# Group norm on two buffer sets, a five-step preparation, and norms and weights loaded sooner

## The chip, the cores and the metric

The kernel runs on all 8 cores of one Trainium2 chip. Each core works on its own half of one batch row and shares nothing with the others. A time is the device time in microseconds of the slowest core. Engines: TensorE (PE, its weight loads PEld), VectorE (DVE), ScalarE (ACT), GpSimd (POOL), SyncE (SP, which here only issues DMAs).

## The reference

Two layers; each computes

```
h = rms_norm(x, pre_w);  za, zb, zc, zd, gate = split(h @ w_in)
ya = rwkv7_mixer(token_shift(za, mu), ...)      # decay, in-context rate, delta-rule state, group norm
yb = swa_sink_attention(zb, sinks)              # window 128
yc = pool_mixer(zc, ...);  yd = spatial_gating(zd, ...)
x  = x + rms_norm(concat(ya, yb, yc, yd) * silu(gate) @ w_out, post_w)
```

x is 4 x 2048 x 2048 in float32. In rwkv7_mixer the keys are normalised by their length per head (`kk / max(sqrt(sum(kk*kk)), 1e-12)`), the decay is accumulated over time, and the result y is normalised per head of 64 (`(y - mu) * rsqrt(var + eps)`), scaled, and gets a bonus term before it is multiplied by the gate.

## The kernel before, in words

A core computes 1024 output tokens and, ahead of them, the 1024 tokens that its recurrence needs. Tokens go in tiles of 512 through **units** (layer, tile, full): UNITS has 8, of which 3 and 5 are light (only what the recurrent state needs). A unit's projections are cut into weight groups X, A0 to A3, GA, GB, GC, Q, C, GD, VD, U and, for the output projection, O0 to O3; a group has 3 or 4 **chunks** of 16 matmuls of 512 columns. The output projection of a full unit runs inside the next full unit, between its A3 and its GA (PEND names the unit whose output is still to come). Chunks use two PSUM banks in turn, and ScalarE and VectorE evict each (`act_ck`, `dve_ck`): a chunk can't start before the one two back is evicted. Everything else uses a ring of three PSUM banks (`take`, `emptied`).

The order of all work is one list, SCHED, written by `schedule()` in **slots**: a slot is half a chunk. Items are put at slots, and each engine walks the same list and does its own part of each item (`act_pp`, `dve_pp`, ...), in order, waiting on semaphores. Items that matter here:

- `na`, `nb`, `nt`: norm of one x tile of 128 rows. na squares (ACT, line 760), DVE adds eps, POOL takes the power; nb writes the scaled bf16 tile xn (line 770); nt transposes on PE (line 514) and DVE writes hT. One xn and, after unit 0, one xt buffer. SP loads tile 0 of a unit at na, and tile i + 1 at nb of tile i, after xn of tile i is written (`x_load`, line 1393).
- `pp`, the preparation of one of four head pairs p, before in four steps k. PE makes the two low-rank products (lines 565, 566) and at k = 1 the key norm (line 570) of ACT's square (line 863); ACT does tanh (858, 860), two exponentials (867, 869), Ln and Exp (871, 873) and a line (874); DVE does scan and maximum (1005, 1007), four products (1011 to 1018) and the last two (1024, 1025), of which the last is `("end", u, p)`; POOL does three (1271, 1274, 1285). All use tp[0] to tp[3], of which there is one set, so the next pair's tanh waits for the end of this one.
- `rp`, `rs`, `rw`, `ru`, `rh`: the recurrence, in four blocks of 13 slots; it starts after the last pair's end.
- `gn`: group norm of one pair in four steps: mean on PE, yc on DVE (1074), square on ACT (901), variance on PE (679), Ln and Exp (905, 907), two products on DVE (1077, 1079), sum on POOL (1298), last product (1083), `("y", u, p)`.
- `fo`: post-norm and residual on DVE (line 1180), tile by half tile, each with an `xr` load (`res_load`) and a store by SP.

Weights have two buffers. At a group's last chunk SP issues the load of the group after the next (`w_load`, line 1362). In unit 0 POOL issues the loads itself, from float32 (`first_load`, line 1207), and SP stores eight groups to scratch; the other groups are converted from HBM to HBM by POOL's DMAs (`cast`, line 1191) at the chunks that CAST_IN names, up to unit 4. The post-norm weights come in four pieces of 512 columns, spread over 128 partitions (`load_pw`, line 1435), into two buffers `pw` that DVE's eviction of an O chunk (line 994) needs. They lie in the same memory as `rs`, `bon` and `yc` of the group norm, as does `xr`.

## Time and profile before

| | |
|---|---|
| Median of 2 runs | 2598.16 us (2585.06 to 2611.26) |
| The profiled execution | 2608.35 us |
| Its span, slowest core (2) | 2606.5 us (cores: 2564.5 to 2606.5) |
| Granted TensorE clock, by core | 0.898 to 0.910 |
| PE busy | 1952.4 us, 75% |
| DVE, ACT, POOL busy | 1180.8, 974.5, 414.3 us |
| Chain that ended last | PE 42%, DMA 20%, issue 12%, ACT 11%, DVE 11% |

A row of the timeline gives the start in us, the duration, the engine and line, the operation, what it writes and reads, and in brackets the engine's idle time before it with what ended it. A wait for several semaphores is put down to the last. Rows are of core 2, the slowest.

### The profile page before, as it was taken

The page shows a single profiled execution, that of the slowest core. Times are in us where ns is not written, and L with a number is a line of the kernel's source. Part 1 is how long each engine was busy: PE and PEld are TensorE (multiplying, and loading weights), DVE is VectorE, ACT ScalarE, POOL GpSimd, SP SyncE. Part 2 cuts the span into 40 slices and gives each one's busy share as a digit, 9 for nine tenths or more (in the row PEclk, how much of TensorE's full clock was granted, in tenths as well). Part 3 has the DMA queues.
Part 4 walks back from the last instruction along what each step waited for, and adds up shares of the span by engine and source line. Part 5 has one row for each costly group of instructions (what it writes and reads, how often), then busy time and mean ns, then how long its engine had stood idle before and what let it go on. Part 6 is the DMA issues. An engine that isn't in the chain of part 4 may idle for free.

```text
span 2606.5 us, 55627 instructions; the slowest of 8 cores (2564.5 to 2606.5 us)
## 1 busy us (share of the span) xinstructions
PE 1952.4 (75%) x21868; PEld 987.0 (38%) x22208; DVE 1180.8 (45%) x1934; ACT 974.5 (37%) x1639; POOL 414.3 (16%) x686
## 2 busy tenths in 40 slices
PE   3788766586877786676779767857887997888892
PEld 2244432243433343333344234524443453344341
DVE  1444534344353553253434446555445574554432
ACT  3424434222353421264522434355234455422420
POOL 1302122000222100211200112121011212200210
PEclk9899888788998998898989889877998998999996
DMA  8886678768557667535467753233244332345243
GB/s 196 207 176 115 122 133 163 126 174 190 153 148 149 161 164 175 165 110 182 130 163 160 205 146 119 78 126 114 107 155 161 140 116 75 114 139 187 102 162 113
DMA packets 45327, 379.32 MB, mean 146 GB/s; under 512 B 5136, under 2 KB 5392, under 8 KB 22160
## 3 DMA queue, kind: packets, MB, share of 16 engines
q1 hardware_dynamic: 39024, 298.42, 33.6%
q0 software_dynamic: 6048, 77.34, 20.5%
q8 instruction: 180, 2.95, 0.5%
q14 instruction: 75, 0.61, 0.1%
HBM read 413.75 MB, written 91.23 MB: 194 GB/s over the span
## 4 chain that ended last, share of the span: by engine, by line
PE 42%; DMA 20%; issue 12%; ACT 11%; DVE 11%; POOL 2%; DVEq 0%; SPq 0%; ACTq 0%; POOLq 0%
PE dense L554 19%; PE dense L549 11%; PE solve L574 6%; DMA sb_xr<-x 5%; DMA sb_pw<-post_norm_w 4%; DMA sb_xt<-x 3%; PE comm L574 2%; DMA sb_wbuf<-wsc_in 2%; DMA sb_xr<-x_scratch 2%; ACT sb_xn L760 2%; DVE sb_xr L1180 1%; PE dense L551 1%; DMA sb_xt<-x_scratch 1%; DMA sb_wbuf<-w_in_p 1%; DVE sb_PR L1032 1%
## 5 line engine op out<-in xcount | busy, mean ns | idle before, releaser
L554 PE MATMUL dense<-sb_hT,sb_wbuf 128*128 128x512 bf16 (+1 forms) x4246 | 1055.1, 396 | 129.2 <-DMA sb_wbuf<-wsc_in 25.7
L554 PEld LDWEIGHTS dense<-sb_hT,sb_wbuf 128*128 128x128 bf16 x4464 | 420.6, 102 | 607.3 <-issue 227.1
L549 PE MATMUL dense<-sb_wbuf,sb_yT 128*128 128x512 bf16 x1447 | 364.2, 399 | 49.5 <-ACT sb_aob L837 23.7
L549 PEld LDWEIGHTS dense<-sb_wbuf,sb_yT 128*128 128x128 bf16 x1536 | 143.8, 101 | 207.2 <-issue 67.8
L1043 DVE TENSOR_TENSOR sb_TT<-solve,sb_TT 128x512 bf16<-128x512 f32 x160 | 110.0, 688 | 163.1 <-PE solve L574 163.0
L837 ACT ACTIVATE sb_aob<-dense 128x512 bf16<-128x512 f32 x96 | 57.3, 596 | 328.9 <-DVE sb_hT L994 328.9
L1032 DVE TENSOR_TENSOR sb_PR<-solve,sb_cb 128x512 bf16<-128x512 f32 x256 | 163.4, 681 | 28.9 <-PE solve L574 28.2
L994 DVE TENSOR_TENSOR sb_hT<-dense,sb_pw 128x512 bf16<-128x512 f32 x96 | 66.3, 691 | 229.8 <-PE dense L549 162.9
L1291 POOL TENSOR_TENSOR sb_Hf<-sb_hs,sb_sC 128x256 f32<-128x256 f32 x64 | 43.2, 674 | 673.4 <-DVE sb_hs L1057 673.4
L881 ACT CAST sb_PR<-solve 128x512 bf16<-128x512 f32 x128 | 74.9, 585 | 165.9 <-PE solve L574 165.9
L574 PE MATMUL solve<-sb_PR 64*64 64x64 bf16 x4608 | 107.4, 197 | 34.6 <-issue 19.9
L988 DVE SCALAR_TENSOR_TENSOR sb_yT<-sb_shb,dense 128x512 bf16<-128x512 f32 x96 | 65.8, 686 | 146.5 <-ACT sb_shb L808 146.4
L984 DVE SCALAR_TENSOR_TENSOR sb_rk<-dense,sb_pcol,sb_shb 128x512 f32<-128x512 f32 x56 | 42.0, 750 | 197.4 <-ACT sb_shb L806 188.9
L806 ACT ACTIVATE sb_shb<-dense,sb_pcol 128x512 f32<-128x512 f32 x96 | 65.1, 685 | 156.0 <-PE dense L554 154.6
L1180 DVE SCALAR_TENSOR_TENSOR sb_xr<-sb_hT,sb_sm,sb_xr 128x1024 f32<-128x1024 bf16 x48 | 61.5, 1282 | 123.1 <-DMA sb_xr<-x 75.7
L808 ACT ACTIVATE sb_shb<-dense 128x512 f32<-128x512 f32 x96 | 56.7, 596 | 159.2 <-PE dense L554 159.0
L574 PEld LDWEIGHTS solve<-sb_PR 64*64 64x64 bf16 x4608 | 92.9, 114 | 51.3 <-issue 51.3
L514 PE MATMUL comm<-sb_cb,sb_xn 128*128 128x128 bf16 x512 | 48.1, 249 | 81.1 <-ACT sb_xn L770 52.5
L882 ACT CAST sb_PR<-solve 128x512 bf16<-128x512 f32 x160 | 94.6, 592 | 28.8 <-PE solve L574 28.6
L574 PE MATMUL solve<-sb_TT,sb_PR 64*64 64x64 bf16 x2560 | 72.9, 198 | 40.7 <-DVE sb_TT L1043 19.3
L551 PE MATMUL dense<-sb_wbuf,sb_hT 128*128 128x512 bf16 x358 | 97.4, 414 | 2.2 <-issue 0.6
L574 PEld LDWEIGHTS solve<-sb_TT,sb_PR 64*64 64x64 bf16 x2560 | 55.6, 111 | 113.0 <-issue 113.0
(175 smaller groups left out, 2975.3 us busy)
## 6 DMA issues: line engine op xcount, KB each, us to landing
sb_wbuf<-wsc_in SPq DMA_DIRECT2D x41, 2048.0 KB, 8.6
sb_wbuf<-wsc_in SPq DMA_DIRECT2D x35, 1536.0 KB, 7.6
sb_wbuf<-wsc_out SPq DMA_DIRECT2D x24, 2048.0 KB, 8.6
wsc_in<-w_in_p POOLq DMA_DIRECT2D x13, 2048.0 KB, 23.9
sb_wbuf<-w_in_p POOLq DMA_DIRECT2D x8, 2048.0 KB, 18.9
wsc_out<-w_out_p POOLq DMA_DIRECT2D x8, 2048.0 KB, 24.5
sb_xr<-x SPq DMA_DIRECT2D x32, 512.0 KB, 7.3
x_scratch<-sb_xr SPq DMA_DIRECT2D x32, 512.0 KB, 3.9
```

The source lines that it names most:

```text
L549: mm = e.matmul(P[:, :], lhsT=yT[:, k, c * 128:(c + 1) * 128], rhs=wt[:, k, :], start=s_, stop=t_)
L551: mm = e.matmul(P[:, :], lhsT=hh[:, k, c * 128:(c + 1) * 128], rhs=wt[:, k, :], start=s_, stop=t_)
L554: mm = e.matmul(P[:, 0:m], lhsT=wt[:, k, c * 128:(c + 1) * 128], rhs=hh[:, k, 512 - m:512], start=s_, stop=t_)
L574: mm = e.matmul(P[h_, cols], lhsT=lf(h_), rhs=rf(h_), start=start, stop=stop, skip_group_check=True)
L806: e.activation(out=ringbuf(u, g, c)[:, 1:513], in_=P[:, :], func=AF.Identity, scale=pc(l, MU + ci)).then_inc(*a_ck.hit(key))
L881: e.copy(out=PR[:, :, 0:64], in_=tiles(SB[1][:, :], 8)).then_inc(*a_rw.hit(("LT", u, d, st)))
L882: e.copy(out=PR[:, :, 384:448], in_=tiles(SB[2][:, :], 8)).then_inc(*a_rw.hit(("L", u, d, st)))
L988: e.scalar_tensor_tensor(out=yT[:, GATES[g] + c, :], in0=ringbuf(u, g, c)[:, 0:512], scalar=1.0, in1=P[:, :], op0=ALU.add, op1=ALU.mult)\
L994: e.tensor_tensor(out=obuf(n)[:, c, m * 512:(m + 1) * 512], in0=P[:, :], in1=pw[:, m % 2, :], op=ALU.mult).then_inc(*v_ck.hit(key))
L1032: e.tensor_tensor(out=PR[:, (j // 2) * 4 + p, :], in0=SB[m % 3][:, :], in1=C_("mask"), op=ALU.mult).then_inc(*v_rw.hit(("rp", u, d, m)))
L1043: e.tensor_tensor(out=TT[:, :, :], in0=tiles(SB[0][:, :], 8), in1=TT[:, :, :], op=ALU.add).then_inc(*v_rw.hit(("TT", u, d, st)))
L1180: e.scalar_tensor_tensor(out=xr[:, h, :], in0=obuf(n)[:, i, h * 1024:(h + 1) * 1024], scalar=sm[:, 59:60], in1=xr[:, h, :], op0=ALU.mult, ...
```

## The change

The diff, cut to its core:

```diff
         late = u > 0 and not UNITS[u - 1][2]
-        n0, ns = (b0 - 22, 5) if late else (b0 - 30, 6)
+        n0, ns = (b0 - 22, 5) if late else (b0 - 36, 8)
+        if u == 1:
+            n0, ns = b0 - 60, 10
         if u == 0:
             n0, ns = -1, 0
+            for i in range(4):
+                put(-1, "na", u, i)
         for i in range(4):
-            put(n0 + ns * i, "na", u, i)
+            if u:
+                put(n0 + ns * i, "na", u, i)
             put(n0 + ns * i + 2 if u else -1, "nb", u, i)
...
             busy = s + (5 if late else 6)
-            for k in range(4):
-                put(s + (0, 1, 3, 4)[k], "pp", u, p, k)
-            ends.append(s + 4)
+            for k in range(5):
+                put(s + ((0, 1, 2, 3, 4) if late else (0, 1, 2, 4, 5))[k], "pp", u, p, k)
+            ends.append(s + 5)
         r0 = ends[-1] + 2
...
-                put(gs + 3 * p + k, "gn", u, p, k)
+                put(gs + 3 * p + (0, 2, 4, 5)[k], "gn", u, p, k)
...
     if it[0] == "pp":
-        return (2, 1, 0, 0)[it[3]]
+        return (2, 1, 0, 0, 0)[it[3]]
     if it[0] == "gn":
...
-        yc = sb(st, "yc", [128, 512])
-        rs_ = sb(st, "rs", [128, 512])
+        yc = sb(st, "yc", [128, 2, 512])
+        rs_ = sb(st, "rs", [128, 2, 512])
...
+            q.wait_ge(d_small, "all")
...
-        if t:
+        if u:
...
-            e.activation(out=xn[:, sl], in_=xtile(u, i)[:, sl], func=AF.Square, scale=D ** -0.5, accum_out=sm[:, o0 + h:o0 + h + 1])\
+            sq = xn[:, sl] if u else yT[:, 4 * i + 2 * h:4 * i + 2 * h + 2, :].rearrange("p a t -> p (a t)")
+            e.activation(out=sq, in_=xtile(u, i)[:, sl], func=AF.Square, scale=D ** -0.5, accum_out=sm[:, o0 + h:o0 + h + 1])\
...
+        if t:
+            q.wait_ge(p_nrm, NT[t - 1] + (1,))
...
         if k == 0:
+            q.wait_ge(v_ck, (u, "A%d" % p, 1))
+            q.wait_ge(p_pre, ("ss",) + ps_)
+            e.activation(out=sqb[:, :], in_=kS, func=AF.Square, scale=pc(l, KK + p)).then_inc(*a_pre.hit(("sq", u, p)))
             q.wait_ge(v_pre, ("end",) + ps_)
...
             e.activation(out=tp[2][:, :], in_=common(it, 1)[:, :], func=AF.Tanh, scale=0.5, bias=pc(l, A0 + p)).then_inc(*a_pre.hit(("ta", u, p), emptied(it, 1)))
-            q.wait_ge(v_ck, (u, "A%d" % p, 1))
-            q.wait_ge(p_pre, ("ss",) + ps_)
-            e.activation(out=sqb[:, :], in_=kS, func=AF.Square, scale=pc(l, KK + p)).then_inc(*a_pre.hit(("sq", u, p)))
-        elif k == 1:
+        elif k == 2:
             q.wait_ge(g_pre, ("end",) + ps_)
...
             e.activation(out=tp[1][:, :], in_=tp[1][:, :], func=AF.Exp, scale=-C0 / 2).then_inc(*a_pre.hit(("eneg", u, p)))
-            q.wait_ge(v_pre, ("max", u, p))
             e.activation(out=tp[0][:, :], in_=tp[3][:, :], func=AF.Ln).then_inc(*a_pre.hit(("ln", u, p)))
...
-            e.activation(out=gsq[:, :], in_=yc[:, :], func=AF.Square).then_inc(*a_gn.hit(("sq", u, p)))
+            e.activation(out=gsq[:, :], in_=yc[:, p % 2, :], func=AF.Square).then_inc(*a_gn.hit(("sq", u, p)))
...
-            q.wait_ge(v_gn, ("q",) + pp_)
-            e.activation(out=rs_[:, :], in_=common(it)[:, :], func=AF.Ln, bias=mhalf[:, 1:2]).then_inc(*a_gn.hit(("ln", u, p), emptied(it)))
+            q.wait_ge(v_gn, ("q", u, p - 2))
+            q.wait_ge(v_gn, ("q", PEND[u], 3))
+            e.activation(out=rs_[:, p % 2, :], in_=common(it)[:, :], func=AF.Ln, bias=mhalf[:, 1:2]).then_inc(*a_gn.hit(("ln", u, p), emptied(it)))
...
-            e.activation(out=rs_[:, :], in_=rs_[:, :], func=AF.Exp, scale=-0.5).then_inc(*a_gn.hit(("rs", u, p)))
+            e.activation(out=rs_[:, p % 2, :], in_=rs_[:, p % 2, :], func=AF.Exp, scale=-0.5).then_inc(*a_gn.hit(("rs", u, p)))
...
+
+    def dve_lo(q, e, it):
+        if it[1] == 0:
+            q.wait_ge(d_small, "all")
+            ui = C_("ui").unsqueeze(1).to_broadcast([128, L * 4, 128])
+            wv = wsT[:].rearrange("p l g i -> p (l g) i")
+            e.tensor_tensor(out=wv, in0=wv, in1=ui, op=ALU.mult).then_inc(*v_set.hit("mask"))
...
         if k == 1:
-            q.wait_ge(g_pre, ("sg1", u, p))
-            e.tensor_tensor_scan(out=tp[1][:, :], data0=C_("rm"), data1=tp[0][:, :], initial=0.0, op0=ALU.mult, op1=ALU.add).then_inc(*v_pre.hit(("cs", u, p)))
+            q.wait_ge(v_pre, ("end",) + before_pair(u, p))
             q.wait_ge(p_pre, ("ss", u, p))
...
         elif k == 2:
+            q.wait_ge(g_pre, ("sg1", u, p))
+            e.tensor_tensor_scan(out=tp[1][:, :], data0=C_("rm"), data1=tp[0][:, :], initial=0.0, op0=ALU.mult, op1=ALU.add).then_inc(*v_pre.hit(("cs", u, p)))
+        elif k == 3:
             q.wait_ge(a_pre, ("rn", u, p))
...
-            q.wait_ge(v_gn, ("y", u, p - 1))
-            e.tensor_tensor(out=tiles(yc[:, :], 8), in0=AR[:, p, :, 1, :], in1=tiles(common(it)[:, :], 8), op=ALU.subtract).then_inc(*v_gn.hit(("yc", u, p), emptied(it)))
+            q.wait_ge(v_gn, ("y", u, p - 2))
+            e.tensor_tensor(out=tiles(yc[:, p % 2, :], 8), in0=AR[:, p, :, 1, :], in1=tiles(common(it)[:, :], 8), op=ALU.subtract).then_inc(*v_gn.hit(("yc", u, p), emptied(it)))
...
-            e.scalar_tensor_tensor(out=yc[:, :], in0=yc[:, :], scalar=pc(l, LNW + p), in1=rs_[:, :], op0=ALU.mult, op1=ALU.mult).then_inc(*v_gn.hit(("q", u, p)))
+            e.scalar_tensor_tensor(out=yc[:, p % 2, :], in0=yc[:, p % 2, :], scalar=pc(l, LNW + p), in1=rs_[:, p % 2, :], op0=ALU.mult, op1=ALU.mult).then_inc(*v_gn.hit(("q", u, p)))
...
+            q.wait_ge(g_gn, (u, p - 1))
...
-            e.scalar_tensor_tensor(out=yT[:, p, :], in0=yc[:, :], scalar=pc(l, LNB + p), in1=yT[:, p, :], op0=ALU.add, op1=ALU.mult).then_inc(*v_gn.hit(("y", u, p)))
+            e.scalar_tensor_tensor(out=yT[:, p, :], in0=yc[:, p % 2, :], scalar=pc(l, LNB + p), in1=yT[:, p, :], op0=ALU.add, op1=ALU.mult).then_inc(*v_gn.hit(("y", u, p)))
...
             if (c, h) == (0, 0):
-                if m == 0:
-                    if PEND[n] is not None:
-                        q.wait_ge(v_gn, ("y", u, 3))
+                if m == 0 and n == NU:
+                    q.wait_ge(v_gn, ("y", u, 3))
                     load_pw(q, u, 0)
-                if m < 3:
+                if 0 < m < 3 or n == NU and m == 0:
                     load_pw(q, u, m + 1)
-            if (m, c, h) == (3, 0, 0):
+            if (m, c, h) == (2, 0, 0):
                 res_load(q, u, 0)
                 res_load(q, u, 1)
+        if (g, c, h) == ("A3", 1, 0) and full and PEND[n] is not None:
+            q.wait_ge(v_gn, ("y", PEND[n], 3))
+            load_pw(q, PEND[n], 0)
+            load_pw(q, PEND[n], 1)
         if (g, c, h) == ("VD", 0, 0):
...
             e.dma_start(out=sgub[:].rearrange("p g i -> p (g i)"), in_=sgub_d[l:l + 1, :].partition_broadcast(128)).then_inc(*d_sgub.hit(u))

```

**Norms.** In unit 0 the squares of all four tiles come first, written to parts of yT instead of xn, and then the four normalising passes; the wait for the previous tile's transposes moves from na to nb. In unit 1 the norms begin 60 slots before the unit, ten apart (before: 30, six apart); in units 2, 3, 5 and 7, 36 slots before, eight apart. Units 4 and 6 follow a light unit and keep 22 and five.

**Preparation.** Five steps. ACT's square is the first thing in a pair; DVE's maximum comes at k = 1, its scan and ACT's exponentials at k = 2, the four products at k = 3, the last two at k = 4; steps at slots 0, 1, 2, 4, 5 (after a light unit 0 to 4), before 0, 1, 3, 4. The distance between pairs stays six (five); the recurrence starts one slot later.

**Group norm.** yc and rs have two sets, used in turn, and the steps of a pair stand at slots 0, 2, 4, 5 instead of 0 to 3, pairs still three apart, so that neighbours overlap.

**Loads.** SP asks for the first two pieces of the post-norm weights at the second chunk of A3, after a wait for the pending unit's last `("y", ..., 3)`; before, at the first chunk of O0. In the last output stage they stay. The first two residual loads move from O3 to O2. The wait for the small weights (`d_small`) moves from every start to the first preparation and to a mask product on DVE at `lo` of unit 0.

## Rows read from the trace of the kernel before

**Rows 1.** Stretches: us, busy us by engine, PEclk, DMA share, GB/s.

```profile
0.00:560.00 560.00, 384.54 (x4076) 192.67 (x4139) 226.33 (x362) 204.19 (x329) 99.47 (x174) 0.89 0.79 154
...
560.00:2606.00 2046.00, 1567.83 (x17792) 794.28 (x18069) 954.48 (x1573) 770.35 (x1310) 314.82 (x512) 0.90 0.48 143
```

**Rows 2.** PE's waits over the span: total us, times, longest us.

```profile
PE comm L570 <- ACT sb_sqb L863: 97.0, 30, 17.7
...
PE comm L679 <- ACT sb_gsq L901: 33.9, 16, 7.6
```

**Rows 3.** Line 1373 (first x loads), then timeline: start, us, what.

```profile
L1373 SPq DMA_DIRECT2D sb_rk<-x x2: 552/814/1077, 4.4 to 5.5; - x2
...
DMA to landing us min/median/max: 11.8/23.0/28.9
...
25.95 1.06 ACT L760 ACTIVATE sb_xn<-sb_xs 128x1024 bf16<-128x1024 f32 x1 [1.25 <-PE comm L514]
...
42.89 2.19 ACT L770 ACTIVATE sb_xn<-sb_rk,sb_sm 128x1024 bf16<-128x1024 f32 x2 [1.19 <-POOL sb_sm L1232]
...
48.19 4.04 PE L554 MATMUL dense<-sb_hT,sb_wbuf 128*128 128x512 bf16 x9 [1.95 <-DVE sb_hT L957]
```

**Rows 4.** Timeline, ACT and PE around the third tile of unit 1's norms.

```profile
286.03 1.06 ACT L760 ACTIVATE sb_xn<-sb_xt 128x1024 bf16<-128x1024 f32 x1 [11.77 <-DMA sb_xt<-x]
...
291.62 0.32 PE L574 MATMUL solve<-sb_AR,sb_Bt 64*64 64x128 bf16 x2 [13.07 <-DVE sb_PR L1032]
```

**Rows 5.** Timeline, SP and PE in the output stage of unit 1.

```profile
416.62 17.77 SPq L1362 DMA_DIRECT2D sb_wbuf<-wsc_out  x2
...
434.49 2.08 SPq L1435 DMA_DIRECT2D sb_pw<-post_norm_w  x2
...
482.10 0.33 SPq L1362 DMA_DIRECT2D sb_wbuf<-wsc_out  x1
...
471.63 4.00 PE L549 MATMUL dense<-sb_wbuf,sb_yT 128*128 128x512 bf16 x9 [23.69 <-ACT sb_aob L837]
...
517.58 3.19 PE L549 MATMUL dense<-sb_wbuf,sb_yT 128*128 128x512 bf16 x7 [7.78 <-DMA sb_wbuf<-wsc_out]
```

**Rows 6.** Timeline, SP and PE at the output stage of unit 4.

```profile
1318.45 15.36 SPq L1362 DMA_DIRECT2D sb_wbuf<-wsc_out  x2
...
1345.48 0.74 PE L574 MATMUL solve<-sb_PR 64*64 64x64 bf16 x20 [6.11 <-issue]
...
1357.76 0.64 PE L574 MATMUL solve<-sb_TT,sb_PR 64*64 64x64 bf16 x16 [8.02 <-ACT sb_PR L882]
```

**Rows 7.** Timeline, SP and ACT before the first tile of unit 3.

```profile
1048.63 17.17 SPq L1362 DMA_DIRECT2D sb_wbuf<-wsc_in  x2
...
1089.42 1.06 ACT L760 ACTIVATE sb_xn<-sb_xt 128x1024 bf16<-128x1024 f32 x1 [16.90 <-DMA sb_xt<-x_scratch]
```

**Rows 8.** Timeline, all engines, one pair of unit 2's preparation.

```profile
847.62 0.68 DVE L1025 TENSOR_TENSOR sb_Kt<-sb_tp 128x512 bf16<-128x512 f32 x1
...
848.43 1.28 ACT L858 ACT_TABLE_LOAD   x1 [3.92 <-DVE sb_Kt L1025]
...
850.88 0.72 ACT L863 ACTIVATE sb_sqb<-sb_rk,sb_pcol 128x512 bf16<-128x512 f32 x1
...
851.75 0.38 PE L570 MATMUL comm<-sb_sqb,sb_cb 128*128 128x512 bf16 x1 [4.14 <-ACT sb_sqb L863]
...
851.96 8.54 PE L554 MATMUL dense<-sb_hT,sb_wbuf 128*128 128x512 bf16 x31
...
852.28 0.75 DVE L984 SCALAR_TENSOR_TENSOR sb_rk<-dense,sb_pcol,sb_shb 128x512 f32<-128x512 f32 x1 [3.32 <-ACT sb_shb L806]
...
852.95 1.22 DVE L1005 TENSOR_TENSOR_SCAN sb_tp<-sb_cb,sb_tp 128x512 f32<-128x512 bf16 x1
...
854.08 0.67 DVE L1007 TENSOR_SCALAR sb_tp<-comm 128x512 f32<-128x512 f32 x1
...
865.08 0.68 DVE L1025 TENSOR_TENSOR sb_Kt<-sb_tp 128x512 bf16<-128x512 f32 x1
```

More of the change, by code:

```diff
@@ L499, in pe_prog @@
         q.wait_ge(d_cst, "cb")
-        q.wait_ge(d_small, "all")
         q.wait_ge(v_set, "all")
@@ L729, in pe_sg @@
         q.wait_ge(v_sg, ("vn", u, 3))
+        q.wait_ge(v_set, "mask")
         for i in range(4):
@@ L930, in dve_prog @@
         q.wait_ge(a_set, "es")
-        e.tensor_scalar(out=es[:, :], in0=es[:, :], scalar1=2.0, scalar2=None, op0=ALU.mult).then_inc(*v_set.hit("es2"))
-        q.wait_ge(d_small, "all")
-        ui = C_("ui").unsqueeze(1).to_broadcast([128, L * 4, 128])
-        wv = wsT[:].rearrange("p l g i -> p (l g) i")
-        e.tensor_tensor(out=wv, in0=wv, in1=ui, op=ALU.mult).then_inc(*v_set.hit("all"))
+        e.tensor_scalar(out=es[:, :], in0=es[:, :], scalar1=2.0, scalar2=None, op0=ALU.mult).then_inc(*v_set.hit("es2", "all"))
         q.wait_ge(v_set, "all")
@@ L1018, in dve_pp @@
             e.scalar_tensor_tensor(out=Bt[:, p, :], in0=tp[0][:, :], scalar=-0.5, in1=tp[2][:, :], op0=ALU.mult, op1=ALU.mult).then_inc(*v_pre.hit(("B", u, p)))
-        elif k == 3:
+        elif k == 4:
             q.wait_ge(g_pre, ("kf", u, p))
@@ L1271, in pool_pp @@
             e.tensor_scalar(out=tp[0][:, :], in0=tp[0][:, :], scalar1=1.0, scalar2=1.0, op0=ALU.add, op1=ALU.mult).then_inc(*g_pre.hit(("sg1", u, p)))
-        elif k == 2:
+        elif k == 3:
             q.wait_ge(a_pre, ("km", u, p))
@@ L1297, in pool_gn @@
             q.wait_ge(v_gn, ("bon", u, p))
-            e.tensor_tensor(out=yc[:, :], in0=yc[:, :], in1=bon[:, :], op=ALU.add).then_inc(*g_gn.hit((u, p)))
+            e.tensor_tensor(out=yc[:, p % 2, :], in0=yc[:, p % 2, :], in1=bon[:, :], op=ALU.add).then_inc(*g_gn.hit((u, p)))
     def pool_ac(q, e, it):
```

2 lines of the change are left out of this document (1 added, 1 removed).

## The prediction

> **What bounds the kernel now.** I read the page's busy shares first, then TensorE's waits, then the stretches with their DMA share, and last the timelines around the longest waits. TensorE is busy for 384.5 us of the first 560 and for 1567.8 us of the rest [rows 1], so about 654 us of the 2606.5 us span are idle; no other engine is busy for half of it. The idle time is made of hundreds of short waits and a few long ones. The largest group of short ones, 97.0 us in 30 pieces, is the key norm's matmul (line 570) waiting for ScalarE's square; the group norm's variance matmul (line 679) adds 33.9 us [rows 2]. The long ones are transfers: until 560 us the DMA engines are busy for 0.79 of the time, after it for 0.48 [rows 1]. So two questions decide: what does a transfer that is issued sooner gain while the DMA engines are nearly full, and does TensorE's wait for the square set the pace of a pair, or only stand in the shadow of something longer?
>
> **The change, part by part.** One slot below is half a dense chunk.
>
> *First unit's norms.* Before, each tile runs alone. Now all four pairs of squares go first, so the first normalising pass waits for the last x tile. The last two are issued at 4.4 and 5.5 us and the slowest load there takes 28.9 us [rows 3]: landed at 33.9 (33.3 to 34.4). Squares take 2.2 us (two of 1.06 with their reads), so normalising starts at 36.1. With one xn buffer a tile then costs 2.19 us of ScalarE and 1.25 us of waiting for the transposes, 3.44 us [rows 3]; the fourth starts at 46.4, and from there to the first dense matmul it is 48.19 - 42.89 = 5.3 us [rows 3], so 51.7 us. That is **+3.5 us**: the early start (the small weights are no longer waited for) is lost to the tile that lands last. Ends: -6 if that tile lands with the others, +5.
>
> *Second unit's norms* start 30 slots sooner, ten slots apart. Four x loads of 1 MB move into the time of the first unit's weight loads, ahead of SP's stores to scratch of GB and GC, which POOL's next first loads wait for; POOL's power steps also stand ahead of those loads and of casts. Now ScalarE waits 11.77 us for the third tile and TensorE 13.07 us behind it [rows 4]. With eight slots between a tile's normalising and the next tile's squares, most of it is covered: **-12 us** (0 to -13).
>
> *Other norms.* In units 2, 3, 5 and 7 the first tile moves six slots sooner. In unit 3 its load is issued behind the weights of C, 17.2 us after those of Q, and ScalarE waits 16.90 us [rows 7]. It will be issued behind Q's weights instead, 17 us sooner, while ScalarE asks some 12 us sooner: **-5 us** (0 to -15). Units 4 and 6 keep their places.
>
> *Post-norm weights.* SP now asks for the first two pieces at the second chunk of A3. SP runs ahead, so they leave as soon as A2's end has let O0's weights go. In unit 1 that is 416.9 instead of 434.49 us [rows 5]. TensorE's 23.69 us of waiting ended when they landed. Without it O0 would end at 482.1 - 23.7 = 458.4. But O1's weights leave at 434.1, and O2's needed 517.58 - 482.10 = 35.5 us to land [rows 5]; at that rate O1's land at 469.6. The start of O1 moves from 482.1 to 469.6, 12.5 us, not 23.7. O2's weights are then issued at 458 and land before they are asked for, which takes the 7.78 us too. **-20 us** (0 to -31). In unit 4 the step is 15.4 us sooner, with waits of 6.11 and 8.02 us behind it [rows 6]: **-14 us** (-8 to -16). Elsewhere nothing long is covered. The price is a new wait of SP for the last group-norm row: queued behind it are the same two loads and O1's weights. Only in unit 7 is that row written close by, one slot after SP's place and three before O0; there it may cost 0 to 5 us, taken as 0 because SP needs O1's weights out only at slot 684. The two residual loads one group sooner meet no wait I find in front of the first residual step: 0.
>
> The trace shows 256 KB taking tens of microseconds beside the weight loads and casts [rows 1, 5], which is why I don't take the whole 23.7 us. The Trainium skill (DMA: Bandwidth & Descriptors, "Issuing engines are not separate DMA queues") says that transfers issued by any engine run on the same 16 DMA engines and interleave. By that rule alone a load issued sooner only takes its share from the others, and the gains before 560 us would be nothing; the rival B below prices this.
>
> *Group norm.* Two sets of yc and rs, and the variance matmul two slots behind the mean instead of one. TensorE's waits there are 33.9 us in 16 pieces [rows 2]. A half chunk between them covers the short ones, but attention and norms share the stretch, and ScalarE and VectorE still answer in order: half, **-17 us** (0 to -34).
>
> *The preparation.* Follow one pair [rows 8]. Kt ends; ScalarE loads a table (1.28 us) and does two tanh; then the square (720 ns, 0.61 us to its successor); then the eviction; VectorE evicts at 852.28, scans at 852.95, takes the maximum at 854.08; the next Kt starts at 865.08. Period: 865.08 - 847.62 = 17.46 us. TensorE has 4.14 us to spare in it. So the wait for the square is not the pace: the pace is the round through ScalarE, VectorE and back, as tp[0..3] exist once. In the new order the square leaves the round (-0.6 us), but the maximum now stands in front of the scan (+0.67), and the third eviction between B and Kt (+0.75): some 18.25 us. A square that needed a table of its own would add 1.28 us, now in the shadow. TensorE's 97 us thus turn into waits for dense banks, not into time. Twelve pairs (units 1, 2 and 7) run at this pace: +9.6 us; the recurrence starts one slot later in each unit, so TensorE has a half chunk more done by then, 2.2 us (31 matmuls take 8.54 us [rows 8]; a half chunk is 8), three times: -6.6. Net **+3 us** (-50 to +60).
>
> **Sum**: 3.5 - 12 - 20 - 14 - 5 - 17 + 3 = -61.5. A quarter of the gains before 560 us (32 us) I expect back, as weights and casts close up: +8. **-53 us** (rounded) against the profiled execution's 2608.35 us, or 2555. That execution stood 10.2 us above the median of the two runs shown, so **2545 us**, 2.0% faster. About 2% is what a measurement of this kernel can tell from no change; 2% is 2546, so my forecast sits on the border.
>
> **Rivals.**
> *B, the transfers give it back.* For: 0.79 DMA share until 560 us, and four casts are written into the output stage of unit 1 (CAST_IN). Against: 0.21 of that time is free, and x loads move away from it. Then -12 and -20 are lost: -53 + 24 = -29, 2569 us.
> *C, the square was the pace.* If the round through the engines gives way once TensorE isn't held (evictions finding their chunk done), most of 97.0 us goes: another -45 us, 2500 us. Against it, every link of the 17.46 us round is closed without the square.
> *D, the round gets longer: slower than before.* Place: each of 32 pairs, where evictions, fo and group norm steps now stand between the first and the last step of a pair, and pairs of the light units meet them at slots one to six later. Price: each microsecond is 32 us. At 0.8 us it is in my sum for twelve pairs; from 19.4 us per pair it eats the 53 us, and from 21 us (+3.5 us x 32 = 112) it ends at 2657, slower by 2%.
> *E, the early loads aren't early*, as SP stands in an older wait at A3: the pieces leave as before; -53 + 26 = 2571 us.
>
> **How the numbers follow.** Forecast 0.55, of which 0.32 lie below 2546 and 0.23 above; its own range is 2520 to 2572. B with E 0.18, C 0.18, D 0.09, of which 0.04 beyond 2%. Faster 0.32 + 0.18 = 0.50; within 2% 0.23 + 0.18 + 0.05 = 0.46; slower 0.04. The range 2497 to 2590 takes in the main of C at its lower end and the mild part of D at its upper.
>
> **What would show it.** In the profile after: the first dense matmul near 51.7 us (start); no wait of ScalarE over 5 us for unit 1's x tiles; the first pw load at about 17 us before O1's weights and no wait for it over 5 us, but a wait of about 10 us for O1's weights in unit 1; waits of line 679 under 20 us; waits of line 570 nearly gone while dense matmuls wait that much more for VectorE's evictions, and the tables of two pairs in unit 2 about 18.2 us apart. I am wrong if that distance is well under 17.4 us (C) or over 19 us (D), or if the O stage of unit 1 is as long as before (B).

## The result, and the profile after

| | before | after |
|---|---|---|
| Median | 2594.06 us (10 runs) | 2521.35 us (11 runs) |
| Ratio, 95% interval | | 0.971 (0.968 to 0.975): faster |
| The profiled execution | 2608.35 us | 2507.03 us |
| Spans of the cores | 2564.5 to 2606.5 | 2479.2 to 2505.5 |

In some executions of either kernel the cores of one die, or of both, are granted a clearly lower clock and take longer; the ratios compare the others. The forecast was 2545 us (own range 2520 to 2572), with -53 us for the whole; 2.9% of the 2598.16 us shown are 75 us, and between the two profiled executions it is 101 us. The direction held; the range held with 1 us to spare at its lower end; the size fell short. Most of what is missing lies in two terms, the group norm and the norms. The preparation, the largest edit, gave nothing inside the whole: the changed kernel with the old preparation measured faster.

The busy row of the page after:

```profile
PE 1960.8 (78%) x22208; PEld 976.5 (39%) x22208; DVE 1171.6 (47%) x1934; ACT 978.4 (39%) x1643; POOL 423.3 (17%) x686
```

TensorE's waits on the slowest core (1), columns as in [rows 2]:

```profile
PE comm L518 <- ACT sb_xn L779: 66.4, 7, 38.7
PE solve L579 <- DVE sb_TT L1057: 48.8, 12, 18.4
PE dense L558 <- DVE sb_yT L1000: 47.8, 11, 19.9
PE dense L558 <- DVE sb_rk L996: 42.3, 16, 4.5
...
PE comm L684 <- ACT sb_gsq L909: 12.2, 3, 8.8
PE comm L575 <- ACT sb_sqb L866: 11.4, 5, 4.1
```

The busy times of the two pages (1960.8 and 1952.4 us) can't be compared: the page of the kernel before holds 21868 matmuls, 340 short of the 22208 of the page after, so its busy time is too small. With all records, core 1 before reads (columns: us, then busy us of PE, PEld, DVE, ACT and POOL, PEclk, DMA share, GB/s):

```profile
0.00:2610.00 2610.00, 1990.60 (x22208) 984.02 (x22208) 1179.06 (x1934) 974.23 (x1639) 414.83 (x686) 0.91 0.53 145
```

Over the six cores that have all records in both kernels, TensorE's busy time fell from 1991.4 to 1960.3 us while the span fell from 2583.8 to 2495.5 us. So some 31 of 88 us are busy time, and the rest is waiting. (The idle time ahead of the prediction, 654 us, is too large for the same reason: on core 3 before, with all records, it is 604 us.) The last two rows answer [rows 2]: the square's 97.0 us are 11.4, the group norm's 33.9 are 12.2. The first row is mostly the start (38.7 us in one piece). The three rows below it are waits for VectorE, which evicts the dense banks (L1000, L996) and feeds the solver (L1057).

The start, core 2, answering [rows 3]:

```profile
37.54 1.06 ACT L767 ACTIVATE sb_yT<-sb_rk 128x1024 bf16<-128x1024 f32 x1 [0.85 <-DMA sb_rk<-x]
...
39.63 2.17 ACT L779 ACTIVATE sb_xn<-sb_xt,sb_sm 128x1024 bf16<-128x1024 f32 x2
...
49.94 2.19 ACT L779 ACTIVATE sb_xn<-sb_rk,sb_sm 128x1024 bf16<-128x1024 f32 x2 [1.25 <-PE comm L518]
...
55.23 2.34 PE L558 MATMUL dense<-sb_hT,sb_wbuf 128*128 128x512 bf16 x5 [1.95 <-DVE sb_hT L969]
```

The last tile's squares begin at 37.54, the four scalings follow 3.44 us apart, and the first dense matmul is at 55.2 us, 7.0 later than before.

The output stage of unit 1, answering [rows 5] (SP's issues, then TensorE):

```profile
400.44 0.85 SPq L1453 DMA_DIRECT2D sb_pw<-post_norm_w  x2
418.20 24.09 SPq L1377 DMA_DIRECT2D sb_wbuf<-wsc_out  x2
...
451.11 1.01 PE L553 MATMUL dense<-sb_wbuf,sb_yT 128*128 128x512 bf16 x2 [8.69 <-DMA sb_wbuf<-wsc_out]
...
497.92 0.69 DVE L1006 TENSOR_TENSOR sb_hT<-dense,sb_pw 128x512 bf16<-128x512 f32 x1 [13.96 <-DMA sb_pw<-post_norm_w]
...
499.09 0.42 PE L579 MATMUL comm<-sb_Wb,sb_TT 64*64 64x64 bf16 x8 [10.28 <-DVE sb_Wb L1062]
```

The first two pieces of the post-norm weights are there in time, and the 23.69 us of [rows 5] are gone. Two waits are left: 8.69 us for O1's weights, and 10.28 us behind VectorE, which itself waits 13.96 us for a later piece of the post-norm weights (12.6 to 16.2 us on four cores). From the end of A3 to the end of O3 the stage takes 126.2 us, mean of eight cores, where it took 132.4.

One pair of unit 2's preparation, answering [rows 8] line by line in the new order:

```profile
788.15 0.68 DVE L1039 TENSOR_TENSOR sb_Kt<-sb_tp 128x512 bf16<-128x512 f32 x1
788.96 1.28 ACT L870 ACT_TABLE_LOAD   x1 [5.27 <-DVE sb_Kt L1039]
...
792.87 0.68 DVE L1018 TENSOR_SCALAR sb_tp<-comm 128x512 f32<-128x512 f32 x1
793.47 1.22 DVE L1022 TENSOR_TENSOR_SCAN sb_tp<-sb_cb,sb_tp 128x512 f32<-128x512 bf16 x1
...
801.07 0.72 ACT L866 ACTIVATE sb_sqb<-sb_rk,sb_pcol 128x512 bf16<-128x512 f32 x1 [0.43 <-DVE sb_rk L996]
801.56 3.19 PE L558 MATMUL dense<-sb_hT,sb_wbuf 128*128 128x512 bf16 x7 [4.85 <-DVE sb_rk L996]
...
806.25 0.68 DVE L1039 TENSOR_TENSOR sb_Kt<-sb_tp 128x512 bf16<-128x512 f32 x1
```

The maximum stands ahead of the scan, the next pair's square comes 5 us before this pair's end, and from end to end it is 806.25 - 788.15 = 18.10 us, where it was 17.46. TensorE's wait is now for a dense bank.

### The profile page after: what moved, and what is told of

It reads as the page before. It is cut to its first block, busy times and chain, and to the rows that moved or that the text cites. A ratio compares the mean times of both kernels' runs of the same rounds, so it can differ in the third digit from the quotient of the medians.

```text
span 2505.5 us, 56054 instructions; the slowest of 8 cores (2479.2 to 2505.5 us)
## 1 busy us (share of the span) xinstructions
PE 1960.8 (78%) x22208; PEld 976.5 (39%) x22208; DVE 1171.6 (47%) x1934; ACT 978.4 (39%) x1643; POOL 423.3 (17%) x686
## 4 chain that ended last, share of the span: by engine, by line
PE 51%; DMA 16%; ACT 12%; issue 9%; DVE 9%; POOL 2%; another core or an unknown queue 1%; SPq 0%; DVEq 0%; ACTq 0%; POOLq 0%
PE dense L558 23%; PE dense L553 12%; PE solve L579 7%; DMA sb_xr<-x 5%; PE comm L579 3%; DMA sb_wbuf<-wsc_in 2%; PE dense L555 2%; DMA sb_wbuf<-w_in_p 2%; DMA sb_xt<-x 1%; DMA sb_xt<-x_scratch 1%; DMA sb_wbuf<-wsc_out 1%; DMA sb_xr<-x_scratch 1%; DVE sb_xr L1195 1%; DMA sb_rk<-x 1%; ACT L879 1%
## 5 line engine op out<-in xcount | busy, mean ns | idle before, releaser
L558 PE MATMUL dense<-sb_hT,sb_wbuf 128*128 128x512 bf16 (+1 forms) x4464 | 1081.4, 391 | 157.8 <-DVE sb_yT L1000 47.8
L558 PEld LDWEIGHTS dense<-sb_hT,sb_wbuf 128*128 128x128 bf16 x4464 | 415.3, 101 | 658.6 <-issue 266.5
L553 PE MATMUL dense<-sb_wbuf,sb_yT 128*128 128x512 bf16 x1536 | 379.7, 397 | 43.0 <-issue 11.2
L1057 DVE TENSOR_TENSOR sb_TT<-solve,sb_TT 128x512 bf16<-128x512 f32 x160 | 110.0, 687 | 150.9 <-PE solve L579 150.6
L889 ACT CAST sb_PR<-solve 128x512 bf16<-128x512 f32 x128 | 74.9, 585 | 167.8 <-PE solve L579 167.6
L996 DVE SCALAR_TENSOR_TENSOR sb_rk<-dense,sb_pcol,sb_shb 128x512 f32<-128x512 f32 x56 | 42.0, 750 | 199.1 <-ACT sb_shb L815 197.1
L1000 DVE SCALAR_TENSOR_TENSOR sb_yT<-sb_shb,dense 128x512 bf16<-128x512 f32 x96 | 65.9, 686 | 143.3 <-ACT sb_shb L817 142.9
L579 PEld LDWEIGHTS solve<-sb_TT,sb_PR 64*64 64x64 bf16 x2560 | 55.1, 110 | 126.5 <-issue 126.2
L555 PE MATMUL dense<-sb_wbuf,sb_hT 128*128 128x512 bf16 x384 | 96.8, 398 | 0.0
## 6 DMA issues: line engine op xcount, KB each, us to landing
sb_wbuf<-wsc_in SPq DMA_DIRECT2D x41, 2048.0 KB, 10.3
```

The source lines that it names most:

```text
L553: mm = e.matmul(P[:, :], lhsT=yT[:, k, c * 128:(c + 1) * 128], rhs=wt[:, k, :], start=s_, stop=t_)
L555: mm = e.matmul(P[:, :], lhsT=hh[:, k, c * 128:(c + 1) * 128], rhs=wt[:, k, :], start=s_, stop=t_)
L558: mm = e.matmul(P[:, 0:m], lhsT=wt[:, k, c * 128:(c + 1) * 128], rhs=hh[:, k, 512 - m:512], start=s_, stop=t_)
L579: mm = e.matmul(P[h_, cols], lhsT=lf(h_), rhs=rf(h_), start=start, stop=stop, skip_group_check=True)
L889: e.copy(out=PR[:, :, 0:64], in_=tiles(SB[1][:, :], 8)).then_inc(*a_rw.hit(("LT", u, d, st)))
L1000: e.scalar_tensor_tensor(out=yT[:, GATES[g] + c, :], in0=ringbuf(u, g, c)[:, 0:512], scalar=1.0, in1=P[:, :], op0=ALU.add, op1=ALU.mult)\
```

## The experiments

**How they are read.** Beside the ratio I use the **mean core**: the mean span of a die's four cores, over all runs and dies whose mean granted clock is at least 0.898. The slowest of eight cores decides a run's time and scatters by tens of microseconds; the mean core is known to 2 to 4 us (the errors take the two dies of an execution as independent). Differences are against the kernel before in the same set of runs (2576.0, 2577.2, 2575.7 and 2560.5 us). A table at the end of this section has all of them. I also read, in one execution each, when SP issues each group's weight load, as a mean over cores 0, 2, 3 and 6: that says at which stage time is won. Two executions of kernels that take equal time can differ by 15 us at a stage there, so only steps of several microseconds within a stage are used.

One rival runs through all of these comparisons: the granted clock. Among the cores of one kernel, on the dies counted above, 0.010 less granted clock goes with 30 us more (slope over all runs, correlation -0.7). The kernels differ in it too: 0.906 to 0.909 in the kernel before, 0.913 in the changed one, 0.917 and 0.918 in those with the four-step preparation. An estimate from that slope: 0.005 of clock go with some 15 us. Whether the clock makes the time, or waits make both, no run here decides.

### The parts alone, on the kernel before

**Preparation alone.**

```diff
-            for k in range(4):
-                put(s + (0, 1, 3, 4)[k], "pp", u, p, k)
-            ends.append(s + 4)
+            for k in range(5):
+                put(s + ((0, 1, 2, 3, 4) if late else (0, 1, 2, 4, 5))[k], "pp", u, p, k)
+            ends.append(s + 5)
 # and the key square, the maximum and the scan at their new steps
```

> The kernel before with the five-step preparation alone (key square first, scan moved to its own step, other slots). Theory 1 (the pace of a pair is the round through ACT, DVE and POOL; the square was only where TensorE stood when the round came due): the waits of the ones matmul for the key square fall from 97.0 us to below 15 us, waits of dense matmuls for an emptied bank take their place, the distance between two pairs' tanh in unit 2 goes from 17.46 to about 18.1 us, and the time is 5 to 20 us longer than before (ratio 1.002 to 1.008). Rival 2 (the square was the pace): the distance falls below 17 us and the time is 40 us or more shorter (ratio 0.985 or less).

Measured: ratio 0.9937 (0.990 to 0.997), mean core -9.0 us. The pair distance in unit 2 is 18.09 us, as theory 1 had it, so the square was not the pace, and the waits for the key square fell to 12.4 us on core 2, as theory 1 also had it. But the kernel is a little faster, not 5 to 20 us slower. The gain doesn't lie where pairs run at their own pace, and the waits for the group norm's square grew (33.1 to 37.3 us over the eight cores before, 53.1 to 57.0 here). On the slowest core (5):

```profile
PE comm L514 <- ACT sb_xn L770: 56.9, 6, 24.5
PE comm L679 <- ACT sb_gsq L900: 56.7, 15, 10.9
```

**Post-norm weights alone.**

```diff
+        if (g, c, h) == ("A3", 1, 0) and full and PEND[n] is not None:
+            q.wait_ge(v_gn, ("y", PEND[n], 3))
+            load_pw(q, PEND[n], 0)
+            load_pw(q, PEND[n], 1)
```

> The kernel before with the post-norm weights of a pending unit loaded ahead of its output weights, and nothing else. Theory 1 (the loads were late for want of an earlier place on SP's queue): the waits for these weights in unit 1 (416 to 518 us) and in unit 4 (1318 to 1358 us) go, 20 to 30 us of the time with them (ratio 0.988 to 0.992). Rival (the transfers share the DMA engines with the weights already on their way, so the earlier load makes those late in turn): less than 10 us (ratio above 0.996), with a new wait for the output weights of 10 us or more.

Measured: 0.989 (0.982 to 0.997), mean core -31.6 us. Theory 1, with part of the rival inside it. By the weight loads the gain in unit 1 is 26 us at the end of O0 and 8 at the end of O1 (on core 2, 1), for O1's weights are then late (core 2, which was already 15.8 us ahead of the kernel before at the end of A3):

```profile
467.25 3.19 PE L549 MATMUL dense<-sb_wbuf,sb_yT 128*128 128x512 bf16 x7 [25.65 <-DMA sb_wbuf<-wsc_out]
```

The prediction had O1 starting at 469.6 in place of 482.1; on core 3 it is 481.32. Unit 4's output stage gives another 12 us, unit 6's some 5.

**Norms alone.**

```diff
-        n0, ns = (b0 - 22, 5) if late else (b0 - 30, 6)
+        n0, ns = (b0 - 22, 5) if late else (b0 - 36, 8)
+        if u == 1:
+            n0, ns = b0 - 60, 10
```

> The kernel before with the norms of units 1 to 7 begun sooner (36 slots ahead and 8 a tile, in unit 1 60 ahead and 10 a tile), and nothing else. Theory 1: the waits of ScalarE for a unit's x tiles no longer reach TensorE; 15 to 30 us are gained (ratio 0.988 to 0.994), about 10 of them by the end of unit 1's first stages and about 10 in unit 3's. Rival: norms begun sooner only wait sooner, and hold ScalarE's queue meanwhile: within 5 us of before (ratio 0.998 to 1.002).

Measured: 0.9931 (0.988 to 0.998), mean core -27.3 us. Theory 1 in the sum, not in its places: the largest step, 14 us, lies between the ends of Q and U of unit 2, where unit 3's first x tiles are normed; 8 lie between Q and U of unit 1 and another 7 between Q and VD of unit 4, at the norms of units 2 and 5; by the end of unit 1's first stages it is 2 to 5, where 10 were expected. There the wait of [rows 4] is gone, but one for the first tile has come in its place:

```profile
154.14 1.06 ACT L762 ACTIVATE sb_xn<-sb_xt 128x1024 bf16<-128x1024 f32 x1 [10.82 <-DMA sb_xt<-x]
...
158.35 0.31 PE L576 MATMUL solve<-sb_AR,sb_Bt 64*64 64x128 bf16 x2 [9.41 <-DVE sb_PR L1034]
```

**Group norm alone.**

```diff
-                put(gs + 3 * p + k, "gn", u, p, k)
+                put(gs + 3 * p + (0, 2, 4, 5)[k], "gn", u, p, k)
...
-        yc = sb(st, "yc", [128, 512])
-        rs_ = sb(st, "rs", [128, 512])
+        yc = sb(st, "yc", [128, 2, 512])
+        rs_ = sb(st, "rs", [128, 2, 512])
...
-            q.wait_ge(v_gn, ("y", u, p - 1))
+            q.wait_ge(v_gn, ("y", u, p - 2))
```

> The kernel before with the group norm on two sets of buffers and at its new slots, and nothing else. Theory 1: the ones matmul's waits for the group norm's square fall from 33.9 us to about 12 us, and 15 to 30 us of the time go (ratio 0.988 to 0.994). Rival: these waits only move to the next matmul that needs the group norm's result or an emptied bank, and the time stays within 5 us (ratio 0.998 to 1.002).

Measured: 0.9824 (0.975 to 0.990), mean core -40.7 us: outside theory 1's 15 to 30, and more than TensorE had ever waited at that line (33.9 us; 7.4 to 8.1 are left). The rows point at one that I hadn't read. ScalarE's waits for the group norm's difference yc, before, and with this part alone:

```profile
core 2 of [0, 1, 2, 3, 4, 5, 6, 7], span 2606.5 us
...
ACT sb_gsq L901 <- DVE sb_yc L1074: 74.9, 24, 7.6
```

```profile
core 2 of [0, 1, 2, 3, 4, 5, 6, 7], span 2541.9 us
...
ACT sb_gsq L901 <- DVE sb_yc L1075: 25.2, 13, 6.6
```

Between two pairs of the group norm, in the kernel before, all three engines stand still in turn (timeline, core 2, in unit 5's preparation):

```profile
1718.20 0.63 ACT L907 ACTIVATE sb_rs<-sb_rs 128x512 f32<-128x512 f32 x1
...
1718.93 0.75 DVE L1077 SCALAR_TENSOR_TENSOR sb_yc<-sb_yc,sb_pcol,sb_rs 128x512 f32<-128x512 f32 x1 [7.71 <-ACT sb_rs L907]
...
1726.60 0.74 DVE L1083 SCALAR_TENSOR_TENSOR sb_yT<-sb_yc,sb_pcol,sb_yT 128x512 bf16<-128x512 f32 x1
1727.44 0.69 DVE L1074 TENSOR_TENSOR sb_yc<-sb_AR,comm 128x512 f32<-128x512 bf16 x1
...
1728.22 0.63 ACT L901 ACTIVATE sb_gsq<-sb_yc 128x512 bf16<-128x512 f32 x1 [7.25 <-DVE sb_yc L1074]
...
1728.99 0.58 PE L679 MATMUL comm<-sb_gsq,sb_cb 128*128 128x512 bf16 x1 [6.12 <-ACT sb_gsq L901]
...
1733.79 1.28 ACT L858 ACT_TABLE_LOAD   x1
```

VectorE stands 7.71 us before the product with rs, while work for the preparation is queued behind it. That work then runs ahead of the next yc, so ScalarE stands 7.25 us at the square, with its evictions and the next tanh (1733.79) queued behind. From tanh to tanh, unit 5's pairs, 27.8 and 29.3 us apart before, are 21.9 and 21.8 apart with this part alone. The Trainium skill states the rule that makes it so (PSUM — Partial Sum Buffer, "Engine vs sequencer instructions"): the queues of ScalarE, VectorE and GpSimd are strict FIFO. The rows agree.

**Group norm, second set of buffers only.** As the run before, but at the old slots:

```diff
-                put(gs + 3 * p + (0, 2, 4, 5)[k], "gn", u, p, k)
+                put(gs + 3 * p + k, "gn", u, p, k)
```

> The kernel before with the group norm's second set of buffers and its waits, but at its old slots. With both, the mean core gained 41 us, where the ones matmul had waited 33.9 us in all; ScalarE had waited 74.9 us for the group norm's difference, and 25.2 us were left. Theory 1 (the second set of buffers lets ScalarE go on, and what was held up is the work queued behind the waiting square on ScalarE): 25 to 40 us faster than before (ratio 0.984 to 0.990), ScalarE's waits at this line below 40 us. Rival (what helped is that the steps of a pair stand further apart, at slots 0, 2, 4, 5 in place of 0, 1, 2, 3): below 12 us (ratio above 0.995), these waits above 60 us.

Measured: 0.9988 (0.995 to 1.003), mean core -0.6 us. Theory 1 falls, the rival holds:

```profile
core 2 of [0, 1, 2, 3, 4, 5, 6, 7], span 2581.6 us
...
ACT sb_gsq L901 <- DVE sb_yc L1075: 72.0, 23, 7.4
```

A free buffer doesn't help as long as each engine comes to the step in the same order. All of the gain comes with the wider slots. The slots can't be had without the second set (a pair's yc is then written before the last one's is used up), so slots alone weren't tried.

### The preparation inside the changed kernel

**Four-step preparation.** The changed kernel with the first diff of this section undone.

> The changed kernel with the old four-step preparation (square in the same step as the tanhs, scan without a step of its own), all else as changed. The single parts together gave more than the whole (0.6 + 1.1 + 0.7 + 1.8% against 2.9%). Theory 1 (prep and group norm help each other: with the new preparation alone the waits for the group norm's square rose from 33.9 to 56.7 us, with both parts they are 12.2): this is 10 to 30 us slower than the changed kernel (ratio to before 0.975 to 0.983), and the waits for the key square are back at about 100 us. Rival 2 (the preparation is the part that gives nothing beside the others, since a pair still takes 18.1 us against 17.46): equal to the changed kernel or up to 15 us faster (ratio 0.965 to 0.972).

Measured: 0.964 (0.960 to 0.968), median 2509.42 us, mean core -96.8 us; no other kernel run is faster. Theory 1 of this run falls, rival 2 holds: the changed kernel without its new preparation measured **faster** than with it (ratio 0.964 against 0.971), although the waits for the square are all back (core 2):

```profile
PE comm L575 <- ACT sb_sqb L872: 102.0, 30, 12.1
```

**The square ahead, nothing else.** As the last, and:

```diff
         if k == 0:
+            q.wait_ge(v_ck, (u, "A%d" % p, 1))
+            q.wait_ge(p_pre, ("ss",) + ps_)
+            e.activation(out=sqb[:, :], in_=kS, func=AF.Square, scale=pc(l, KK + p)).then_inc(*a_pre.hit(("sq", u, p)))
             q.wait_ge(v_pre, ("end",) + ps_)
# and gone from behind the two tanhs
```

> As the run before, but the key square is issued ahead of the two tanhs within the old first step; the scan stays where it was. If the pair's round through ACT, DVE and POOL is the pace, the distance between two pairs in unit 2 is 17.5 us less what the tanhs held the square up only if the square was on the round: theory 1 says 16.8 to 17.5 us and the time within 5 us of the four-step kernel or up to 10 us faster than it; rival 2 (the place of the square made the whole difference) says that it takes all that the five-step preparation gained over the four-step one.

Measured: 0.9716 (0.966 to 0.977), mean core -85.3 us. The pair distance is 16.84 us, the 17.45 of the four-step kernel less exactly the 0.61 that the square took on ScalarE:

```profile
791.18 0.68 DVE L1038 TENSOR_TENSOR sb_Kt<-sb_tp 128x512 bf16<-128x512 f32 x1
...
803.51 0.72 ACT L866 ACTIVATE sb_sqb<-sb_rk,sb_pcol 128x512 bf16<-128x512 f32 x1 [0.43 <-DVE sb_rk L997]
808.02 0.68 DVE L1038 TENSOR_TENSOR sb_Kt<-sb_tp 128x512 bf16<-128x512 f32 x1
```

So the round through the engines is the pace. The five-step pair's 18.10 us are 16.84 plus 1.26: 0.60 for the maximum ahead of the scan, 0.66 for an eviction that stands before the last two products. But a pace 0.6 us faster bought nothing. Theory 1 had the time within 5 us of the four-step kernel or faster; this one is 11 us (±4) slower by the mean core (the intervals of the ratios overlap a little). It isn't the pair's distance. A place can be named: unit 2's output stage, from the end of A3 to the end of O3. In the seven kernels with the square ahead it takes 93.6 to 99.1 us, mean of eight cores in one execution each, and in the seven others 87.2 to 91.2. On core 2, in this kernel and then in the four-step one (columns as above):

```profile
816.70:914.20 97.50, 78.50 (x1044) 39.81 (x1061) 45.28 (x66) 31.93 (x69) 11.51 (x14) 0.93 0.65 157
```

```profile
822.50:910.00 87.50, 75.55 (x1043) 39.22 (x1060) 43.87 (x65) 29.62 (x64) 9.93 (x13) 0.98 0.68 163
```

The granted clock is lower there, 0.93 against 0.98. TensorE's busy time is 3 us longer and its idle time 7. What starts the idle time I haven't traced.

**Pipelined start.** The changed kernel, and in unit 0:

```diff
-            for i in range(4):
-                put(-1, "na", u, i)
+            put(-1, "na", u, 0)
+            for i in range(4):
+                if i < 3:
+                    put(-1, "na", u, i + 1)
+                put(-1, "nb", u, i)
+                for h in range(2):
+                    put(-1, "nt", u, i, h)
```

> The changed kernel with the norms of unit 0 in a software pipeline (the squares of the next tile ahead of the scaling and the transposes of this one, in place of all four squares first). The first dense matmul moves from 55.2 us to 45 to 50 us, and all that follows in unit 0 with it: 5 to 9 us faster than the changed kernel if nothing gives it back; 0 if the arrival of unit 0's weights, which share the DMA engines with the x tiles, is the bound from there on.

Measured: 0.9667 (0.961 to 0.973), mean core -87.7 us. The first dense matmul is 7.7 us earlier (core 2):

```profile
47.55 2.76 PE L563 MATMUL dense<-sb_hT,sb_wbuf 128*128 128x512 bf16 x6 [1.95 <-DVE sb_hT L974]
```

In the profiled execution 5 us of it are there at unit 0's end and 12 at the last stages; over the runs it can't be told from nothing.

**Both.** The pipelined start with the square ahead.

> The changed kernel with the pipelined norms of unit 0 and the four-step preparation with the key square ahead of the tanhs. If the gains of the two runs before add up: their sum against the changed kernel, 5 to 20 us faster (ratio to before 0.963 to 0.969). If the five-step preparation was what helped: slower than the changed kernel with the pipelined start alone, by as much as the run with the square moved is slower than the changed kernel.

Measured: 0.9682 (0.963 to 0.973), mean core -95.3 us, 10 (±5) more than without the start. The first expectation holds, the second falls: it is not slower than the changed kernel with the new start.

**Four-step preparation and pipelined start.**

> The changed kernel with the four-step preparation of before and the norms of unit 0 in a software pipeline. If the two gains add up (12 us by the mean core for the preparation, 3 to 10 for the start): 15 to 22 us faster than the changed kernel, ratio to before 0.955 to 0.962. If the pipelined start is lost later, as the four-step kernel with the moved square lost its shorter rounds: the ratio of the four-step kernel, 0.964.

Measured: 0.9659 (0.960 to 0.972), mean core -96.1 us: no more than the four-step kernel without it: the second expectation holds. With the run before it, the start stays between 0 and 10 us. With the new start in both, the square ahead costs 1 us (-95.3 against -96.1) where it cost 11 without it, so the size of that cost is not settled either.

### What turns the preparation's sign

**Preparation and group norm.** Both diffs on the kernel before.

> The kernel before with the five-step preparation and the new group norm together, nothing else. By the mean core the preparation alone gave 9 us, the group norm alone 41, and within the changed kernel the preparation costs 12. Theory 1 (alone it gains only where the group norm's square holds ScalarE up beside a pair, and the new group norm takes that wait away by itself): both together 25 to 35 us faster than before, less than the group norm alone (ratio 0.986 to 0.990). Rival (the two add up, and it is the norms or the weights that turn the preparation's sign): 45 to 55 us faster (ratio 0.979 to 0.983).

Measured: 0.9834 (0.979 to 0.988), mean core -36.4 us, where the two alone add up to -49.7. By the mean core that is just outside theory 1's band (25 to 35) and 9 short of the rival's least; by the ratio it lies between the two bands, at the rival's edge. The two don't add up (by 13 us, ±5), but against the group norm alone the preparation costs only 4 (±4).

**Preparation and norms.**

> The kernel before with the five-step preparation and the norms of units 1 to 7 begun sooner, nothing else. By the mean core the preparation alone gave 9 us, the norms alone 27; preparation and group norm together gave 36 where they should have given 50, so that beside the group norm the preparation costs about 4, and beside all parts it costs 12. Theory 1 (the rest of that cost comes beside the norms: their squares and scalings stand in ScalarE's queue among the five steps of a pair): 15 to 28 us faster than before by the mean core, no more than the norms alone (ratio 0.990 to 0.995). Rival (the two add up, and the norms have no part in it): 33 to 40 us faster (ratio 0.984 to 0.988).

Measured: 0.9837 (0.977 to 0.990), mean core -36.1 us, where the two alone add up to -36.3. The rival holds: no part of the norms in it shows.

| Kernel | ratio | mean core, us | ± |
|---|---|---|---|
| preparation | 0.9937 | -9.0 | 2.4 |
| weights | 0.9890 | -31.6 | 3.7 |
| norms | 0.9931 | -27.3 | 3.7 |
| group norm | 0.9824 | -40.7 | 3.0 |
| its buffers only | 0.9988 | -0.6 | 2.9 |
| group norm + preparation | 0.9834 | -36.4 | 2.9 |
| norms + preparation | 0.9837 | -36.1 | 3.2 |
| all, four-step preparation | 0.9640 | -96.8 | 2.7 |
| all, square ahead | 0.9716 | -85.3 | 3.8 |
| all, five steps, new start | 0.9667 | -87.7 | 4.0 |
| all, square ahead, new start | 0.9682 | -95.3 | 3.9 |
| all, four steps, new start | 0.9659 | -96.1 | 4.2 |

(± is one standard error. The changed kernel itself has 2492.2 us; against the 2576.0 of another set it is some -84, and the kernel before itself differs by up to 17 us between sets.)

Weights, norms and group norm alone add up to -99.6 us, and together, in the four-step kernel, they give -96.8 (the change's start and its earlier residual loads, neither of them run alone, are in it): these three are additive as far as this shows, the sum being known to some 8 us. The preparation gives 9 (±2) alone and costs 4 (±4) beside the new group norm. Inside the whole it costs 9 (±4) against the five-step kernel with the new start, where the start differs too, and 12 against the changed kernel, from another set. That the sign turns rests on these figures together; none is far beyond its error.

**A wait that came in place of the square** is in ScalarE's rows: its wait for the scan, over the span, is 52.5 to 55.8 us on four cores before, 81.0 to 84.6 with the preparation alone, 88.6 to 91.5 in the changed kernel, and 54.4 to 60.0 in the four-step one; the longest single wait goes from 7.0 to 19.1 us. That longest one, in the changed kernel:

```profile
1419.10 0.39 PE L570 MATMUL comm<-sb_lora,sb_wua_s 64*128 64x512 bf16 x1
...
1429.98 1.28 DVE L1195 SCALAR_TENSOR_TENSOR sb_xr<-sb_hT,sb_sm,sb_xr 128x1024 f32<-128x1024 bf16 x1 [13.53 <-DMA sb_xr<-x]
1431.18 1.22 DVE L1022 TENSOR_TENSOR_SCAN sb_tp<-sb_cb,sb_tp 128x512 f32<-128x512 bf16 x1
...
1432.49 0.63 ACT L876 ACTIVATE sb_eb<-sb_tp 128x512 f32<-128x512 f32 x1 [17.89 <-DVE sb_tp L1022]
...
1440.06 3.57 PE L558 MATMUL dense<-sb_hT,sb_wbuf 128*128 128x512 bf16 x8 [20.58 <-DVE sb_yT L1000]
```

VectorE waits 13.53 us for a residual load at the post-norm step (`fo`), the scan is queued behind it, ScalarE's exponentials wait for the scan with an eviction behind them, and TensorE waits 20.58 us for that eviction. With the scan in the tanhs' step it is out before. The four-step kernel has its own wait for a residual load there, 10.85 us, after its scan, and TensorE's is 12.10 us, at the square; the distance between the two pairs' last products there is 30.9 us against 28.2.

This row doesn't explain the cost by itself. The preparation alone has the same wait (longest 16.6 to 17.7 us) and is 9 us faster than before; the kernel with only the square ahead has no such wait over 5.9 us and is as slow as the changed one.

## Why the prediction was right or wrong, point by point

- **Start, +3.5**: the kind was right, the size not; the first dense matmul moved by +7.0. The term that failed is the landing of the last tile: 33.9 taken from the slowest load before, 37.5 after. The rest of the chain (2.2 us of squares, 3.44 us a tile, 5.3 to the first matmul) came out to 0.1 us.
- **Norms, -12 and -5**: -27.3 with these edits alone, and both terms failed in size. Unit 1's gave 2 to 5 by itself, since the wait moved from the third tile to the first (10.82 us). In the whole, four cores have no such wait above 5 us, and VD of unit 0 ends 8.5 us sooner though the start is 7 later. It isn't the later start that gives the load its time: the four-step kernel has that start and still waits 5.5 to 10.3 us on three of the four cores, and the run with preparation and norms has the old start and no wait above 5. So it goes with the new preparation. Unit 3's -5 is 14. ScalarE still waits 12.29 us for that tile on core 2 (16.90 in [rows 7]); with the norms alone its wait falls from 15.3 to 8.1 us over four cores, so my reason, the wait getting shorter, explains some 7 of the 14, and the rest I haven't traced. In the changed kernel:

```profile
1041.54 1.06 ACT L767 ACTIVATE sb_xn<-sb_xt 128x1024 bf16<-128x1024 f32 x1 [12.29 <-DMA sb_xt<-x_scratch]
```

- **Post-norm weights, -20 and -14**: -31.6 measured for the -34, but the sum met by luck in its parts. The loads leave 17.8 us ahead of O1's (17 forecast), O1's weights become the next wait (8.69 us in the whole, about 10 forecast), unit 4 gives 12. Unit 1 gave some 8 over four cores rather than 20: with this part alone TensorE waited 11.2 to 32.6 us for O1's weights, and in the whole VectorE still waits 13.96 us for a later piece, where I had no wait over 5. Unit 6's stage gave 5 that I had at nothing. The Trainium skill's rule (DMA: Bandwidth & Descriptors, "Issuing engines are not separate DMA queues") agrees with the 18 us given back between O0 and O1. By that rule alone I had nothing left before 560 us; 8 of the 26 us were.
- **Group norm, -17**: failed, -40.7. The step that failed was the row that I priced by. I took TensorE's 33.9 us [rows 2] as the ceiling and halved them; the wait that cost was ScalarE's, 74.9 us, with the preparation's and the dense banks' work behind it (with this part alone 25.2). I had even the cause beside it ("ScalarE and VectorE still answer in order") and used it as an argument against the gain. The second set of buffers gave nothing by itself (0.6 us, ±2.9).
- **Preparation, +3**: the chain was right: 18.10 us a pair (18.25 forecast), the square's waits turned into waits for banks, the square was not the pace. The net effect wasn't one number: -9 alone, +9 to +12 in place. What I left out lies outside the pair's own pace: unit 2's output stage is longer wherever the square stands ahead. That the scan is queued behind a step that waits for a DMA is there too, but what it costs isn't shown.
- **Give-back, +8**: for the transfers it happened, inside unit 1's output stage, and was already in that term. Weights, norms and group norm add up within 3 us (known to some 8), so no further give-back shows.
- **Rivals**: B (transfers) was right about its place and wrong about the total: before 560 us its two terms gave some 8 and 2 to 5 us alone instead of 20 and 12, and unit 1's output stage is 6 us shorter, not 20; what made up for it came from later stages. C (the square was the pace) falls with the distances 18.09, 18.10 and 16.84, and with the four-step kernel being the fastest. D falls as it stands, since the pair in unit 2 stayed at 18.10 us; the 9 to 12 us of cost come also with a round of 16.84. E falls: the pieces leave at 400.44.

**What stays open**: what the preparation costs in the whole (weights with preparation weren't run together), and how much of it is the lower granted clock; what makes unit 2's output stage longer when the square stands ahead; whether the start is worth anything.
